# Blocks of the output projection inside an RWKV core: fourteen places of a chunk, or four

### What does this kernel compute?

```python
u = rms_norm(h, norm1_g[l])
proj = (u @ w_in[l]).astype(jnp.float32)
q, k, v, z = jnp.split(proj, [ATTN_WIDTH, 2 * ATTN_WIDTH, 3 * ATTN_WIDTH], axis=-1)
attn = dilated_attention(...)
rw = rwkv7_time_mix(z, ...)
mixed = jnp.concatenate([attn.reshape(b, s, ATTN_WIDTH), rw], axis=-1)
h = h + mixed @ w_out[l]
gate, up = jnp.split(rms_norm(h, norm2_g[l]) @ w_gate_up[l], 2, axis=-1)
h = h + (jax.nn.silu(gate) * up) @ w_down[l]
```

```python
sa = jnp.einsum('bhij,bhj->bhi', state, a)
state = state * w[:, :, None, :] + sa[..., None] * bb[:, :, None, :] + v[..., None] * k[:, :, None, :]
y = jnp.einsum('bhij,bhj->bhi', state, r)
```

### What was edited?

The PE program calls `wout` at four places of a chunk, each time for the eight blocks of a whole column: behind vt, behind bkt, behind x (not in the last chunk) and behind s (not in the last chunk). Before, it called it at fourteen places (nine in the last chunk), for one to six blocks. The number of blocks in a chunk is the same, 32 and 16. The programs of DVE, ACT, SP and POOL and all waits on semaphores stay as they are.

```diff
                 done("vt", ins)
-                wout(2)
+                wout(8)
                 ac("n2")
...
                 prod("w2", "n2", "w")
-                wout(2)
                 ac("n4")
                 dv("n4t")
                 prod("n8", "n4t", "n4")
-                wout(2)
                 dv("w2")
                 prod("w4", "n4", "w")
...
                 done("bkt", ins)
-                wout(2)
+                wout(8)
                 ac("n8")
                 dv("w4")
                 prod("w8", "n2", "w")
-                wout(1)
                 ac("bkt")
...
                 done("x", ins)
                 if not last:
-                    wout(2)
+                    wout(8)
                 dv("w8")
...
                 done("md", every_head(OUT["md"], lambda j, h: (mat["w"][hrow(h), j, :], const[hrow(h), cm:cm + CH])))
-                wout(2 if not last else 1)
                 dv("qt")
                 ac("q")
                 prod("q2", "nt", "n")
                 if not last:
                     pe.wait_ge(staged, i + 2)
                     done("g0", with_a_and_r(i + 1, 0, G0))
-                    wout(1)
-                else:
-                    wout(2)
...
                 if not last:
                     done("g2", with_a_and_r(i + 1, 1, G2))
-                wout(2)
                 if not last:
                     dv("gm0")
                 dv("g1")
                 prod("mt", "md", "n4t")
                 if not last:
-                    wout(2)
                     done("n", a_with_b(i + 1, OUT["n"]))
-                    wout(3)
                     dv("gm1")
-                else:
-                    wout(2)
                 ac("mt")
                 done("sa", every_head(OUT["sa"], lambda j, h: (mat["n2"][hrow(h), j, :], xv[hrow(h), j, :])))
-
-                if not last:
-                    wout(3)
                 dv("sa")
...
                 if not last:
-                    wout(2)
                     for j in range(8):
...
                     done("s", ins)
-                    wout(6)
+                    wout(8)
```

### Where does the old version spend its time?

One profiled execution on the slowest core, in us unless ns is written; L12 is line 12 of the kernel. 1 busy time (PEld: TensorE's weight loads), 2 busy tenths in 40 slices (PEclk: granted clock), 3 DMA queues, 4 the chain that ended last, 5 costly groups with the idle time before them and its releaser, 6 DMA issues.

```text
span 2396.4 us, 51607 instructions
## 1 busy us (share of the span) xinstructions
PE 2320.6 (97%) x20566; PEld 2229.6 (93%) x20566; DVE 1556.0 (65%) x2052; ACT 1009.1 (42%) x1296; POOL 272.3 (11%) x180
## 2 busy tenths in 40 slices
PE   7989999999999999999998999978999999999997
PEld 7989999999999989999998888668999999999997
DVE  6578888888545677779666554356656665654444
ACT  5444444444544445564443222245443334334443
POOL 2244444444100000000110000000000000000000
PEclk9999999999999999999998888889999999999999
DMA  6545554555555655545552110125555555556664
GB/s 219 192 145 170 170 173 171 170 176 177 179 190 185 216 172 190 190 159 191 181 183 83 37 37 28 45 88 168 184 190 180 190 184 184 189 174 194 193 193 136
DMA packets 106960, 387.80 MB, mean 162 GB/s; under 512 B 12016, under 2 KB 12144, under 8 KB 106608
## 3 DMA queue, kind: packets, MB, share of 16 engines
q1 hardware_dynamic: 104544, 377.34, 47.4%
q0 software_dynamic: 1888, 7.87, 1.0%
q10 hardware_dynamic: 432, 1.21, 0.1%
HBM read 384.27 MB, written 2.10 MB: 161 GB/s over the span
## 4 chain that ended last, share of the span: by engine, by line
PE 92%; DVE 5%; ACT 2%; issue 1%; DMA 0%; ACTq 0%; DVEq 0%
PE ps_main L1553 25%; PE ps_main L1555 25%; PE ps_main L1554 25%; PE ps_aux L1778 2%; PE ps_aux L1553 1%; PE ps_aux L1555 1%; PE ps_aux L1554 1%; DVE w_lo L896 1%; PE ps_main L1778 1%; ACT w_hi L488 1%; PE ps_aux L1933 1%; PE ps_aux L1932 1%; PE ps_main L1886 1%; PE ps_main L1885 1%; PE ps_main L1818 1%
## 5 line engine op out<-in xcount | busy, mean ns | idle before, releaser
L896 DVE TENSOR_TENSOR w_lo<-w_raw,w_hi 128x1024 fp32r<-128x1024 f32 x718 | 913.1, 1284 | 535.3 <-ACT w_hi L488 530.0
L488 ACT ACTIVATE w_hi<-w_raw 128x1024 fp32r<-128x1024 f32 x718 | 748.2, 1047 | 746.1 <-PE ps_main L1555 704.9
L1553 PE MATMUL ps_main<-xs,w_hi 128*128 128x256 f32 x1520 | 428.5, 282 | 0.0
L1555 PE MATMUL ps_main<-xs,w_lo 128*128 128x256 f32 x1520 | 424.8, 279 | 0.0
L1554 PE MATMUL ps_main<-xs,w_hi 128*128 128x256 f32 x1520 | 424.6, 279 | 0.0
L1553 PE MATMUL ps_main<-x3s,w_hi 128*128 128x256 f32 x1408 | 395.5, 281 | 3.6 <-DVE x3s L1458 2.4
L1554 PE MATMUL ps_main<-x3s,w_hi 128*128 128x256 f32 x1408 | 393.3, 279 | 0.0
L1555 PE MATMUL ps_main<-x3s,w_lo 128*128 128x256 f32 x1408 | 393.3, 279 | 0.0
L1553 PEld LDWEIGHTS ps_main<-xs,w_hi 128*128 128x128 f32 x1520 | 285.6, 188 | 8.9 <-issue 8.9
L1555 PEld LDWEIGHTS ps_main<-xs,w_lo 128*128 128x128 f32 x1520 | 286.3, 188 | 0.0
L1554 PEld LDWEIGHTS ps_main<-xs,w_hi 128*128 128x128 f32 x1520 | 285.2, 188 | 0.0
(11 more groups left out here) (388 smaller groups left out, 4127.3 us busy)
## 6 DMA issues: line engine op xcount, KB each, us to landing
w_raw<-wmain SPq DMA_DIRECT2D x622, 512.0 KB, 3.3
w_raw<-wdown SPq DMA_DIRECT2D x80, 512.0 KB, 3.6
w_raw<-wdown SPq DMA_DIRECT2D x16, 256.0 KB, 2.7
bias<-bias POOLq DMA_DIRECT2D x8, 384.0 KB, 3.4
x_res<-xt POOLq DMA_DIRECT2D x4, 512.0 KB, 7.3
out<-x_res SPq DMA_DIRECT2D x4, 512.0 KB, 2.6
x_res<-xt SPq DMA_DIRECT2D x2, 512.0 KB, 6.0
x_res<-xt ACTq DMA_DIRECT2D x2, 512.0 KB, 8.8
```

The costliest lines, as they stand in the source:

```text
L488: nc.scalar.activation(whi[:, s, 0:width], raw[:, s, 0:width], ACT.Copy).then_inc(hi_ready, 1)
L896: V.tensor_tensor(wlo[:, s, 0:width], raw[:, s, 0:width], whi[:, s, 0:width].bitcast(F32), ALU.subtract)\
L1553: nc.tensor.matmul(out, whi[:, s, w], high[:, k, :], start=(first and kk == 0), stop=False)
L1555: ins = nc.tensor.matmul(out, wlo[:, s, w], high[:, k, :], start=False, stop=(last and kk == kbs - 1))
```

### What were the times without the change?

| | |
|---|---|
| median of 3 runs | 2409.42 us (2408.59 to 2410.47) |
| the profiled execution: its own time, its span | 2398.02 us, 2396.4 us |
| PE busy | 2320.6 us, 97% of the span |
| weight loads of PE busy | 2229.6 us, 93% |
| DVE, ACT, POOL busy | 1556.0, 1009.1, 272.3 us |
| mean granted clock of PE | 0.969 of full |
| the core, first n2 to first y of the last chunk | 1302.74 to 1534.12 us of the span |

### Did it help?

New time over old: 1.0083, so slower.

The changed kernel takes 2429.73 us, the median of 4 runs (2427.55 to 2430.56), against 2409.94 us (2408.59 to 2412.43, 4 runs) for the kernel before beside it: ratio 1.0083, 95% interval 1.0071 to 1.0096, or 19.8 us slower. Forecast were 2435.5 us within 2420 to 2446.

A forecast was written before the change was run, and what follows sets the result against it. PE's chain was taken to bound the kernel, with DVE's queue setting the waits at w4 and y. Waits +14.3, clock at w4 +7.0 and at y +4.8 made +26.1 us on 2409.42: 2435.5 us, range 2420 to 2446.

The forecast's parts named there:

- The bound: Whole kernel: PE is 92% of the chain that ends last, so time lost in the core arrives at the end.
- Front, +3.7 a chunk from waits: n2 to x: blocks leave n4 to w4, which DVE holds at 6.25 us, and cost time elsewhere; +3.7 us a chunk.
- Clock at w4, 7.0 us: The new wait ahead of w4 may lower PE's clock: 1.75 us a chunk, the middle of 0 to 3.5, four times.
- x to q2, +2.0: A whole column behind x, then q's bare ACT chain, makes x to q2 2.0 us longer a chunk.
- The wait for the residual addition: The column behind x must wait for DVE's addition of the column two before it; costed at nothing.
- q2 to y, -1.8: Without its blocks q2 to y gains only 1.8 us a chunk, since sa's copy waits behind DVE's masks.
- y at half clock, 4.8 us for three, last one unchanged: After about 3 us idle y starts at low clock: 1.6 us each in three chunks, none in the last.
- the clock holds in both waits: Rival: no clock loss ahead of w4 or y, 2423.7 us; chance 0.22 together with its second form.
- Its second form, y alone at the low level: Rival: clock holds at w4, but y starts low, 2428.5 us; 0.22 shared with the clock holding in both waits.
- The clock stays low through q2 to y: Rival: g products and three more stay slow, +5.2 us a chunk, 2451.1 us; chance 0.11.
- Places cost more than waits: Rival: each of 37 places left out saves 0.19 us of PE, 7.0 us faster, 2402.4 us; chance 0.04.
- The edit moves nothing: Rival: a semaphore holds PE at the same times as before, 2409.4 us; chance 0.03.

The follow-up runs named there:

- memset_early: The changed kernel with DVE's two memsets of the stack tile moved to the chunk's start, ahead of n4t's copy: 2420.54 us.
- idle_filled: The changed kernel with extra matmuls, whose results nothing uses, put into PE's idle stretches ahead of n8, w4, y and in the last chunk: 2419.0 us.
- front_only: The kernel before with whole columns only in a chunk's front (behind vt and bkt), the other blocks in portions, seven fewer behind y and s: 2414.58 us.
- sa_first: The changed kernel with DVE's copy of sa ahead of the three masks for the next chunk instead of behind them: 2424.15 us.
- after_y: The changed kernel with the column behind s put into y in the first three chunks, one block after every pair of heads: 2440.87 us.
- before_y: The kernel before with the eight blocks behind y and s put into y in the first three chunks, one after every pair of heads: 2405.62 us.
- fitted: The kernel before with DVE's memsets and copy of sa moved earlier and blocks cut to the remaining waits, eight places a chunk: 2396.68 us.
- spread: The fitted kernel with the columns behind x and s put into x and y, one block per pair of heads; last chunk four in x: 2388.14 us.

### Why was the prediction nearly right, and where it was not?

- **The bound.** Right: PE's chain sets the end (91% of it), and what the core loses arrives there.
- **Front, +3.7 a chunk from waits.** Right: +3.57 and +3.55 us in the two chunks where the clock held. n4 to w4 kept its length to 0.01 us, and memset_early shows that DVE's list sets it.
- **Clock at w4, 7.0 us.** This is the term that failed, by its size. It was 1.75 us in each of four chunks. The clock fell in two of four, at 1.4 us, 2.8 in all, and most of that came back behind it. Set against idle_filled, where the clock held at every w4, the change loses 17.07 - 14.03 = 3.0 us in the fronts and wins 5.03 - 2.38 = 2.65 from x to q2, nearly all of it in the two chunks with a fall: 0.4 us net instead of 7.0. These 6.6 us are about the whole distance between +26.1 and +20.3. The forecast summed the stretches as if each kept the clock it had; a shorter x behind a fall was not in it. That the fall is what shortens x is not shown. Over the change, front_only, sa_first and after_y, which have the same waits at w4, x took 9.27 to 9.31 us from its first matmul to the next one behind it in the four chunks with a fall, and 9.99 on average in the twelve without, but these ranged from 9.10 to 11.00.
- **x to q2, +2.0.** +1.7, +1.6 and +0.5 in the change, for the reason just given; over four chunks +5.03 in idle_filled against a forecast of 5.5. In the last chunk it was -1.5 against a forecast of -0.5. The wait for the residual addition, costed at nothing, did not show in the change; in front_only, where a column starts behind mt, it was 0.7 us a chunk.
- **q2 to y, -1.8.** Right: -1.87, -1.86 and -1.87 us, and the masks ahead of sa's copy are the cause (sa_first). In the last chunk the forecast was no change; its products did start at the same distances until mt, but the clock fell there and cost 1.3 us.
- **y at half clock, 4.8 us for three, last one unchanged.** The size of a y was right (12.5 us against 12.7 forecast). y to the next n2 lost 0.6, 2.2 and 0.9 us, 3.6 in all, against 4.2 with the place saved. The last chunk's y lost 1.5 more, since the clock already fell in mt and sa. So the sum came near in part by luck: the first three chunks lost 14.0 us against 21.2 forecast, the last one 6.3 against 5.0.
- **The rivals.** That the clock holds in both waits is refuted at y in every chunk. Its second form, y alone at the low level, gave 2428.5 us, 1.2 from the result: the clock did not hold at every w4, but its falls there cost 0.4 us net, so it was nearest in time, and I gave it too little. The Trainium skill, page "TensorE: Matmul & The Clock Gate", section "Why this matters for your kernels", would give this time; it names long idle gaps between bursts of matmuls as what brings the clock down. The trace agrees at w4 in the two chunks where waits of 0.65 and 1.44 us left it at 1.00. It disagrees at w4 in the other two, at mt of the last chunk (behind 1.56 us), and in before_y, where the clock fell in two y behind 0.24 us; there the measurement decides. "The clock stays low through q2 to y" did not come about: the g products of chunk 0 last 2.05 us, and the stretch has the forecast's length. "Places cost more than waits" fell with the result; a table with eight places beats fourteen (fitted), but only where no wait opens. "The edit moves nothing" fell with the core's 20.3 us.

### What carries over to other kernels?

Price work that fills a wait at two things: the length of the wait that it covers, and the clock of what follows; here the second was about a third of the loss, and matmuls without any use won 10.7 us. Before moving filler, look at the queue of the engine that ends the wait: moving two memsets and a copy on DVE gave 1.1 us of core by itself, which the times could not tell from nothing, and 12.7 together with a new table of blocks. And the same mixture of a column and small products ran wholly at 1.00 in spread, behind blocks and without a wait, wholly at 0.50 in after_y, behind a wait of 2.85 us, and either way behind 0.24 us in before_y: what stands ahead of such a stretch counts, and a wait at its start puts its clock at risk.

### What was not expected of the hardware?

- Eight blocks mixed into y one at a time did not bring the clock back in 19.1 us at 0.50 (after_y): the n2 behind still starts at half clock. In the change the same eight blocks alone behind s did: the n2 of chunk 1 lasts 1.15 us, and y at 0.50 had ended 5.8 us earlier.
- The same sequence with the same waits keeps the clock once and loses it once in one execution: at w4 in the change (two of four chunks), in y in before_y (one of three kept it). What tells them apart stays open. A wait is not even needed: x of chunk 0 in the kernel before starts at full clock, has no wait ahead of it or inside it, and drops after 5.65 us, where a matmul starts 0.40 us after the last one instead of 0.26:

```profile
1319.49 0.33 PE L1885 MATMUL ps_main<-state,ar_hat 64*64 64x64 f32 x2
...
1324.88 0.33 PE L1886 MATMUL ps_main<-stack,g_a 128*64 128x64 f32 x2
1325.14 0.47 PE L1885 MATMUL ps_main<-state,ar_hat 64*64 64x64 f32 x2
1325.54 0.47 PE L1886 MATMUL ps_main<-stack,g_a 128*64 128x64 f32 x2
```

- In the last weight stream the matmuls of the profiled execution before come 0.113 us apart, and after 0.118, both at granted clock 1.00. The windows of 50 us hold 444 and 426 matmul records, of before and of after:

```profile
2200.00:2250.00 50.00, 50.00 (x444) 50.00 (x443) 25.44 (x28) 20.58 (x24) 0.00 (x0) 1.00 0.59 189
```

```profile
2200.00:2250.00 50.00, 50.00 (x426) 50.00 (x426) 23.19 (x25) 19.99 (x23) 0.00 (x0) 1.00 0.61 195
```

This makes 849.2 against 858.7 us from the core's end to the span's. memset_early and after_y show the shorter stretch too (851.4 and 851.1 us), the other kernels 858.6 to 861.3, so it does not go with the change; its cause is open.
